# Gate one-hots shared out anew, an expert layer's first and last v products by token block, and output by halves

**Profile.** The page is one execution under the profiler, slowest core; times in us unless marked ns, Lnnn a source line. Parts: engine busy times, 40 slices in busy tenths (PEclk is TensorE's granted clock), DMA queues, the critical chain, the costliest instruction groups (busy, mean ns, idle before and its releaser), DMA issues.

```text
span 2367.0 us, 36092 instructions
## 1 busy us (share of the span) xinstructions
PE 2297.9 (97%) x12812; PEld 1956.4 (83%) x12812; DVE 1812.5 (77%) x3789; ACT 1020.1 (43%) x1571; POOL 298.3 (13%) x228
## 2 busy tenths in 40 slices
PE   8999999999999999999999998999999999999998
PEld 7877998598887888888888776888878888888886
DVE  5566886869998777777777767699987777777776
ACT  4643332141334445444444436423344444444444
POOL 0000000064860000000000000457700000000000
PEclk9999999999999999999999999999999999999999
DMA  7444897935116565666665551342165666666663
GB/s 262 172 161 173 333 340 290 423 114 167 56 47 212 170 193 189 189 191 190 191 188 193 210 179 37 107 166 67 30 220 161 189 192 188 193 188 193 188 193 125
DMA packets 97732, 430.08 MB, mean 182 GB/s; under 512 B 11232, under 2 KB 11872, under 8 KB 90720
## 3 DMA queue, kind: packets, MB, share of 16 engines
q1 hardware_dynamic: 97632, 428.75, 54.2%
HBM read 427.66 MB, written 1.05 MB: 181 GB/s over the span
## 4 chain that ended last, share of the span: by engine, by line
PE 79%; DVE 12%; DMA 2%; ACT 1%; issue 1%; SPq 0%; DVEq 0%; ACTq 0%; PEldq 0%
PE ps L521 43%; PE ps L918 16%; PE ps L921 8%; PE ps L874 4%; DVE HN L2033 4%; DVE HN L2031 3%; PE ps L566 2%; PE ps L638 2%; DMA arena<-in_ada 1%; PE ps L589 1%; PE ps L784 1%; DVE arena L2043 1%; PE ps L825 1%; DVE ring_rounded L2051 1%; PE ps L900 1%
## 5 line engine op out<-in xcount | busy, mean ns | idle before, releaser
L521 PE MATMUL ps<-ring_rounded 128*128 128x512 f32 x3072 | 744.3, 393 | 8.5 <-DVE ring_rounded L2051 8.1
L2051 DVE TENSOR_TENSOR ring_rounded<-ring,ring_rounded 128x1024 fp32r<-128x1024 f32 (+1 forms) x688 | 652.5, 960 | 129.9 <-ACT ring_rounded L1380 104.8
L521 PEld LDWEIGHTS ps<-ring_rounded 128*128 128x128 f32 x3072 | 561.6, 189 | 128.4 <-issue 15.5
L918 PE MATMUL ps<-HNHT_rounded,ring_rounded 128*128 128x512 f32 x1632 | 403.3, 389 | 0.0
L918 PEld LDWEIGHTS ps<-HNHT_rounded,ring_rounded 128*128 128x128 f32 x1632 | 306.2, 188 | 63.4
L1386 ACT ACTIVATE ring_rounded<-ring 128x1024 fp32r<-128x1024 f32 x202 | 214.3, 1061 | 237.1 <-PE ps L521 237.1
L521 PE MATMUL ps<-parts 128*128 128x256 f32 (+2 forms) x1216 | 265.3, 307 | 0.1
L921 PEld LDWEIGHTS ps<-HNHT_rounded,ring_rounded 128*128 128x128 f32 x1632 | 222.6, 190 | 15.9
L921 PE MATMUL ps<-HNHT_rounded,ring_rounded 128*128 128x256 f32 x1632 | 227.6, 282 | 0.0
L1377 ACT ACTIVATE ring<-ps 128x256 f32<-128x256 f32 x204 | 78.3, 384 | 336.0 <-PE ps L921 336.0
L2141 DVE TENSOR_TENSOR ring<-ps,ring 128x256 f32<-128x256 f32 x204 | 86.7, 425 | 166.1 <-ACT ring L1377 166.1
(11 more groups left out here) (278 smaller groups left out, 2781.6 us busy)
## 6 DMA issues: line engine op xcount, KB each, us to landing
ring<-in_experts_u SPq DMA_DIRECT2D x256, 512.0 KB, 3.5
ring<-in_experts_v SPq DMA_DIRECT2D x256, 512.0 KB, 3.5
ring<-in_stream SPq DMA_DIRECT2D x45, 2048.0 KB, 8.7
arena<-in_ada SPq DMA_DIRECT2D x96, 512.0 KB, 7.4
arena<-in_keys SPq DMA_DIRECT2D x2, 1024.0 KB, 13.9
ring<-in_stream SPq DMA_DIRECT2D x1, 1792.0 KB, 7.7
ring<-in_stream SPq DMA_DIRECT2D x1, 1664.0 KB, 8.6
ring<-in_stream SPq DMA_DIRECT2D x1, 1040.0 KB, 19.5
```

Of the source, the lines that this page charges most:

```text
L521: mm = pe.matmul(out_, p, q, start=(first and i == 0), stop=(last and i == 2))
L918: pe.matmul(r3(t, 2), exp_uh[:, j % 2, c], ht_both[:, :, k, :], start=(k == 0), stop=False)
L2051: return dve.tensor_tensor(dst, src, h.bitcast(F32), ALU.subtract)
```

**Starting point.**

| | before |
|---|---|
| median of 3 runs | 2367.09 us (2364.46 to 2370.37) |
| profiled execution, own time | 2368.8 us |
| its span in the profile | 2367.0 us |
| PE busy | 2297.9 us (97%) |
| PEld (weight loads) busy | 1956.4 us (83%) |
| DVE (VectorE) busy | 1812.5 us (77%) |
| ACT (ScalarE) busy | 1020.1 us (43%) |
| POOL (GpSimd) busy | 298.3 us (13%) |
| chain that ended last | PE 79%, DVE 12%, DMA 2% |
| of it, one-hots on DVE | L2033 4%, L2031 3% |

**Computes.**

```python
def peer(h, w_q, sub_keys, u_emb, v_emb):          # h: 256 tokens x 1024
    def block(x_t):
        q = jnp.einsum('td,dhk->thk', x_t, w_q).reshape(T, PEER_HEADS, 2, PEER_HALF)
        s = jnp.einsum('thpk,hpnk->thpn', q, sub_keys).astype(jnp.float32)
        sv, si = lax.top_k(s, K)
...
        fv, fpos = lax.top_k(cand, K)
        eidx = jnp.take_along_axis(cidx, fpos, axis=-1)
        gate = jax.nn.softmax(fv, axis=-1)
        u = u_emb[eidx]
        v = v_emb[eidx]
        act = jax.nn.gelu(jnp.einsum('thkd,td->thk', u, x_t).astype(jnp.float32), approximate=False)
        return jnp.einsum('thk,thkd->td', (gate * act).astype(x_t.dtype), v)
...
for l in range(DEPTH_2):
...
    x = x + g2 * peer(h, peer_w_q[l], peer_sub_keys[l], peer_u[l], peer_v[l])
return rmsnorm(x, final_norm)
```

**Modification.** In the gate stretch the third column one-hot of each group is made by ScalarE, as Relu(gate - gate x |key - column|) in two activations (`third_away`, `third_hot`). Seven of the 96 score steps that lay between the groups run before the first group, behind the transposes of the slots. VectorE makes the low part of the first v tile after its last one-hots and no longer inside the loop, then the split of the first token block of tile 0, whose v product TensorE makes before it waits for the last gates. ScalarE casts the second v tile inside its gate loop, and that tile's low part is kept in place.

At the end of a layer the scores of the last tile are made one v product earlier, and the v products of the last two tiles go by token block: both tiles for the first 128 tokens, then both for the others. The last tile uses other buffers for its scores and its high part. The output is stored in four transfers, one for each half row of a token block, each as soon as it is made.

```diff
--- before.py
+++ after.py
@@ -57,7 +57,8 @@
 POOL_GROUPS = 3
 PLAIN_HEADS = 2
 CHOICE_TILES, GATE_TILES = 14, 12
-AFTER_CHOICE, AFTER_EXP = 14, 11
+AHEAD = 7
+AFTER_EXP = 11
 FIRST, SPLIT_AT, G2_AT = 2, 14, 24
 EARLY = CHOICE_TILES + GATE_TILES
 LATE = TILES - EARLY
@@ -109,7 +110,8 @@
 
 def gate_steps(g):
 
-    every = range(GATE_TILES * KT * g // (T // GROUP), GATE_TILES * KT * (g + 1) // (T // GROUP))
+    left = GATE_TILES * KT - AHEAD
+    every = range(AHEAD + left * g // (T // GROUP), AHEAD + left * (g + 1) // (T // GROUP))
     return [(CHOICE_TILES + n, [s % KT for s in every if s // KT == n]) for n in sorted({s // KT for s in every})]
 
 
@@ -118,7 +120,7 @@
 
 def low_in_place(n):
 
-    return n == 0 or n >= EARLY - 2
+    return n < 2 or n >= EARLY - 2
 
 
 
@@ -490,6 +492,8 @@
         end_diag = arena[:, D:2 * D]
         g2_row = arena[:, 2 * D:3 * D]
         hot = hn_flat.rearrange("p (u a t n) -> p u a t n", u=2, a=2, t=GROUP)
+        key_away = r3(ring[:, 11 * D + 512:11 * D + 768], 2)
+        minus_gate = ring[:, 11 * D + 768:11 * D + 768 + T // GROUP]
         NG = T // GROUP
 
         def mod(l, i):
@@ -876,23 +880,24 @@
                     if KT - 1 in steps:
                         mm.then_inc(sem("expert_scored"), 1)
 
-                for n in range(AFTER_CHOICE):
+                for n in range(CHOICE_TILES):
                     early_scores(n, range(KT))
-                pe.wait_ge(sem("early_kept"), l * EARLY + AFTER_CHOICE)
+                pe.wait_ge(sem("early_kept"), l * EARLY + CHOICE_TILES)
                 pe.wait_ge(sem("chosen"), l + 1)
                 for b in range(NB):
                     t = claim((f"slots_{l}", b))
                     for a in range(3):
                         mm = pe.transpose(t[:, a * P:(a + 1) * P], chosen[:, a, b, :], ident)
                     publish(mm, (f"slots_{l}", b))
+                assert all(tile_no[(f"slots_{l}", b)] % 8 != 4 + CHOICE_TILES % 2 for b in range(NB))
+                early_scores(CHOICE_TILES, range(AHEAD))
                 for bank in range(8):
                     pe.wait_ge(sem(f"drained{bank}"), (len(tile_no) - 1 - bank) // 8 + 1)
-                for n in range(AFTER_CHOICE, CHOICE_TILES):
-                    early_scores(n, range(KT))
 
                 def gate_products(g):
                     u = g % 2
                     pe.wait_ge(sem("hot"), l * NG + g + 1)
+                    pe.wait_ge(sem("hot_third"), l * NG + g + 1)
                     pe.wait_ge(sem("hot_last"), l * NG + g + 1)
                     if g >= 2:
                         pe.wait_ge(sem("gates_kept"), l * NG + g - 1)
@@ -905,9 +910,6 @@
                     gate_products(g)
                     for n, steps in gate_steps(g):
                         early_scores(n, steps)
-                pe.wait_ge(sem("early_kept"), (l + 1) * EARLY)
-                pe.wait_ge(sem("gates_kept"), (l + 1) * NG)
-                pe.sem_inc(sem("expert_used"), 1)
 
                 def expert_scores(j, ready):
 
@@ -921,25 +923,36 @@
                         mm = pe.matmul(t[:, 0:T], exp_ul[:, j % E_SLOTS, c], ht_high[:, k, :], start=False, stop=(k == KT - 1))
                     mm.then_inc(sem("expert_scored"), 1)
 
-                def expert_values(j, ready, first=False, last=False, low=None):
+                def expert_values(j, ready, first=False, last=False, low=None, blocks=range(NB), used=True):
 
                     v_low = exp_vl[:, j % E_SLOTS] if low is None else low
+                    v_high = exp_uh[:, 0] if last else exp_vh[:, j % 2]
 
                     pe.wait_ge(sem("expert_gated"), ready)
                     pe.wait_ge(sem("expert_v"), ready)
-                    for b in range(NB):
+                    for b in blocks:
                         for half in range(2):
                             t, c = slice(b * P, (b + 1) * P), slice(half * 512, (half + 1) * 512)
                             mm = in_parts(ps[:, 2 * b + half, :], (act_h[:, j % 2, t], act_l[:, j % 2, t]),
-                                               (exp_vh[:, j % 2, c], v_low[:, c]), first, last)
+                                               (v_high[:, c], v_low[:, c]), first, last)
                             if last:
                                 mm.then_inc(sem("quarter_summed"), 1)
-                    if not last:
+                    if used and not last:
                         mm.then_inc(sem("expert_used"), 1)
+
+                pe.wait_ge(sem("first_block"), l + 1)
+                pe.wait_ge(sem("expert_v"), l * TILES + 1)
+                for half in range(2):
+                    c = slice(half * 512, (half + 1) * 512)
+                    in_parts(ps[:, half, :], (act_h[:, 0, 0:P], act_l[:, 0, 0:P]), (exp_vh[:, 0, c], exp_vl[:, 0, c]), True, False)
+                pe.wait_ge(sem("early_kept"), (l + 1) * EARLY)
+                pe.wait_ge(sem("gates_kept"), (l + 1) * NG)
+                pe.sem_inc(sem("expert_used"), 1)
 
                 base = l * TILES
                 for n in range(EARLY - 1):
-                    expert_values(n, base + n + 1, first=(n == 0), low=None if low_in_place(n) else exp_uh[:, n % 2])
+                    expert_values(n, base + n + 1, first=(n == 0), low=None if low_in_place(n) else exp_uh[:, n % 2],
+                                  blocks=range(n == 0, NB))
                     if n == G2_AT:
                         pe.wait_ge(sem("diag"), SPREADS[f"g2_{l}"] + 1)
                         for i in range(8):
@@ -954,10 +967,15 @@
                         n = EARLY + j
                         expert_scores(n + 1, i * STEP + (l * LATE + j + 2))
                         expert_values(n, i * STEP + (base + n + 1))
-                for n in range(EARLY + turns * STEP, TILES):
-                    if n + 1 < TILES:
-                        expert_scores(n + 1, l * LATE + n + 2 - EARLY)
-                    expert_values(n, base + n + 1, last=(n == TILES - 1))
+                for n in range(EARLY + turns * STEP, TILES - 2):
+                    expert_scores(n + 1, l * LATE + n + 2 - EARLY)
+                    if n == TILES - 3:
+                        pe.wait_ge(sem("expert_summed"), l * LATE + n + 1 - EARLY)
+                        expert_scores(n + 2, (l + 1) * LATE)
+                    expert_values(n, base + n + 1)
+                for b in range(NB):
+                    expert_values(TILES - 2, base + TILES - 1, blocks=(b,), used=(b == 1))
+                    expert_values(TILES - 1, base + TILES, last=True, blocks=(b,))
 
 
             turn_block("mix_0", 0)
@@ -1340,20 +1358,47 @@
                     keep_scores(n)
                 act.wait_ge(sem("slots"), 2 * l + 2)
 
+                def third_away(g):
+
+                    t = g * GROUP + 2
+                    if g >= 2:
+                        act.wait_ge(sem("hot_third"), l * NG + g - 1)
+                    act.activation(key_away[:, g % 2], iota, ACT.Abs, bias=slots_t[:, 1, t:t + 1], scale=-1.0).then_inc(sem("third_away"), 1)
+
+                def third_hot(g):
+
+                    t = g * GROUP + 2
+                    act.wait_ge(sem("third_away"), l * NG + g + 1)
+                    act.activation(hot[:, g % 2, 1, 2, :], key_away[:, g % 2], ACT.Relu, bias=slots_t[:, 2, t:t + 1],
+                                   scale=minus_gate[:, g:g + 1]).then_inc(sem("hot_third"), 1)
+
+                third_away(0)
+                step(act.activation(minus_gate, r3(slots_t[:, 2, :], NG)[:, :, 2], ACT.Copy, scale=-1.0))
+                third_away(1)
+                settle()
+                third_hot(0)
+                third_hot(1)
+                third_away(2)
                 for g in range(NG):
                     act.wait_ge(sem("gates_made"), l * NG + g + 1)
                     act.activation(gates[:, g * GROUP:(g + 1) * GROUP, :], r3(ps[:, 6 + g % 2, :], GROUP)[:, :, CHOICE_TILES:], ACT.Copy)\
                        .then_inc(sem("gates_stored"), 1)
+                    if g + 2 < NG:
+                        third_hot(g + 2)
+                    if g + 3 < NG:
+                        third_away(g + 3)
                     for n, steps in gate_steps(g):
                         if KT - 1 in steps:
                             keep_scores(n)
                     if g == NG - 6:
                         act.wait_ge(sem("expert_v0_arrived"), 16 * (l * len(range(0, TILES, E_SLOTS)) + 1))
                         act.activation(exp_vh[:, 0], exp_v[:, 0], ACT.Copy).then_inc(sem("v_high"), 1)
-                for n in range(1, EARLY + 1):
+                    if g == NG - 4:
+                        act.wait_ge(sem("expert_v1_arrived"), 16 * (l * len(range(1, TILES, E_SLOTS)) + 1))
+                        act.activation(exp_vh[:, 1], exp_v[:, 1], ACT.Copy).then_inc(sem("v_high"), 1)
+                for n in range(2, EARLY + 1):
```

(57 more changed lines are left out.)

**Effect.** Faster: a run takes 0.61% less time than it did.

The changed kernel takes 2353.77 us (median of 7 runs, 2348.55 to 2357.89), the kernel before 2367.09 us (2364.46 to 2370.37): 13.3 us less, ratio 0.9939, 95% interval 0.9927 to 0.9951. The profiled executions have spans of 2367.0 and 2352.0 us.

The account below looks back on a forecast made before the run. VectorE, full at 1.58 us a group, was taken as the bound, with about 1.46 after. Per layer 7 + 2 + 1 + 1.8 - 1 = 10.8 us, twice 21.6, plus tail 2.8: about 24 less, 2343 us, range 2334 to 2355.

Parts of the forecast that it names:

- The handover: After the gate groups: starting the first v product by block hides about 1.8 us a layer.
- the largest term of the sum: Steady gate groups: a group takes about 1.46 us, which gives 0.12 x 60 = 7 us a layer.
- VectorE was full: Steady part of the gate groups: VectorE has no idle time, 85.99 us of 86, 1.58 us a group.
- A group of 1.46 us, 7 us a layer: Steady gate groups: with VectorE about 1.30, TensorE 1.39, GpSimd 1.38 us, a group takes about 1.46, gaining 7 a layer.
- the wait of 1.04 us for the first v tile's low part: Gate loop: moving that low part out of the loop removes this wait, counted as 1 us a layer.
- Seven steps fewer in the groups: Gate groups: seven of 96 score steps moved ahead bring TensorE from 1.43 to about 1.39 us a group.
- Table loads for Abs and Relu on ScalarE: Rival, gate stretch: if no table is shared with Gelu, some 60 us over both layers, about 2403 us; no separate chance.
- A loop of TensorE, ScalarE and TensorE: Milder rival, gate groups: this new loop holds the group at 1.52 us; no separate chance given.
- The start at full clock: First gate groups: seven score steps fill TensorE's wait for the slots; near full clock, about 2 us gained a layer.
- ScalarE's two casts: Gate loop: two casts of v in ScalarE's fuller loop cost back about 1 us a layer.
- The end: Layer ends and program end: 0.52 us wait gone in both layers, last VectorE chain 1.9 us sooner; together about 2.8.
- the store by halves: End of the program: output by halves gives perhaps 0.4 us.

**Why the prediction was right in its direction and nearly twice too large in its gain.**

The prediction said 2343 us, 24 us less than before, with a range of 2334 to 2355. It came out 13.3 us less, at 2353.77 us: inside the range by 1.2 us, and two of the seven executions lay outside it. That it fell inside owes something to luck: the largest term of the sum was three times too large, and the range was just wide enough for it. Most of the others came out near their sizes.

**Main cause.** Each expert layer makes its gates in 64 groups: VectorE, GpSimd and now ScalarE write one-hot tiles, TensorE multiplies them (the gate products) and puts score steps of other tiles between the groups; the v products of the first tiles follow. The kernel got faster mainly because VectorE, which was full there (85.99 us of 86), no longer sets the pace of the groups nor the wait for the first v product, and because the clock stays up in the first groups. Of 15.0 us between the two profiled executions, 13.7 lie in these stretches: 6.2 in the groups from the fourth on, 3.6 in the handover to the v products, 3.5 in the first groups, 0.4 ahead of the first product. With the third one-hot alone back on VectorE the kernel took 2358.91 us, 5.1 more, and first to last product took 1.9 us more a layer. With no score steps ahead of the first group it took 2357.5 us; of these 3.7 us more its trace shows only 1.7, lost in one layer to a fall of the clock. The handover was not undone by itself; its 1.7 and 1.9 us are read from the traces.

**VectorE was full: right.** It was busy 85.99 us of 86, and its period was that of the groups. With the third one-hot put back it is full again (80.00 of 80) and first to last product takes 98.9 us instead of 97.0.

**A group of 1.46 us, 7 us a layer: wrong, and this is the step that failed.** The prediction took TensorE's own limit from its weight loads, 77.99 us busy of 86, 1.43 us a group, and 1.39 with fewer steps; the 1.46 was not worked out from these. But a gap between two weight loads is no free time while the matmuls go on. The kernel with all 96 steps among the groups shows the price with hardly a wait: groups of 1.32 us with one score step and of 1.76 with two, so 0.88 us for a group's products and 0.44 us a step. That is 0.88 + 1.5 x 0.44 = 1.54 us a group before, against 1.58 measured: not 0.12 us a group to be won, but 0.04, as long as no step leaves the groups. With 89 steps the limit is 0.88 + 1.39 x 0.44 = 1.49 us. Measured were 92.4 us for the 60 groups from the fourth on, 1.54 each, and 3.1 us a layer won. Of these 1.0 is the wait of 1.04 us for the first v tile's low part, which left the loop as predicted, so the groups themselves gave 2.1 us instead of 7.

**Seven steps fewer in the groups: given back.** They are 7 x 0.44 = 3.1 us of TensorE's time, but first to last product takes 97.0 us with them out of the groups and 97.1 with them in. With 1.5 steps a group, groups of 1.32 and 1.76 us alternate, and a pair takes 3.08 us. With fewer, two groups of 1.32 us (2.64 together) follow each other 14 times a layer, and there TensorE stands 0.36 us: there are two buffers, a one-hot can be written only when the products of the group before last are done, and from those products' first load to the next ones in that buffer pass 2.98 us (642.19 to 645.17). Of these GpSimd's one-hot starts after 1.37 us (643.56), works 1.38, and is followed 0.23 us later by the products. The prediction compared its 1.38 us with the period, as if only its throughput counted.

**Which producer holds that round trip stays partly open.** With GpSimd's one-hot left out (the fourth token's product taking the third's) first to last product took 94.6 us, with ScalarE's left out 94.7, so either of them ends 2.3 to 2.4 us of waiting a layer. A wait on a long satisfied semaphore in place of GpSimd's left it at 94.6 us, so it is not the number of TensorE's waits. In the changed kernel GpSimd's one-hot ends 0.23 us before the products that need it, VectorE's multiplication of earlier gates, which frees the PSUM bank, 0.30 us before, and ScalarE's one-hot 0.75 us before. Without ScalarE's one-hot the first of these distances is 0.07 us (643.33 to 643.40); without GpSimd's, the second is 0.12 us. So GpSimd's one-hot comes last and VectorE's multiplication close ahead of it, but what fills the 0.16 us between 0.07 and 0.23 was not found.

**The other ways that the prediction named.** Table loads for Abs and Relu on ScalarE would have made the kernel slower: both traces have 23 table loads, and none lies in the gate stretch. A loop of TensorE, ScalarE and TensorE was to hold the group at 1.52 us. The group came to 1.54, but with ScalarE's one-hot done 0.75 us before it is used the loop is not that one.

**The start at full clock: right, but not certain.** Score steps in TensorE's wait for the slots were to keep its clock up and give 2 us a layer. First to fourth product took 6.98 and 5.67 us before and 4.59 and 4.60 after, with a granted clock of 0.61 and 0.76 before and 1.00 after: 3.5 us in all, 4 predicted. Without the steps ahead an idle time of 2.92 us went with a fall of the clock in the second layer (5.95 us) and not in the first (4.30 us); VectorE had the lighter load in both, so it is the clock that makes the difference. With the steps ahead it fell in none of the twelve layers of six traces. The Trainium skill, page "TensorE: Matmul & The Clock Gate", section "Part 1: The HAM clock gate (the "warmup" mystery)", has the throttled clock as the default state that activity releases. The falls behind idle time agree with that (0.61 in the first layer before).

**The handover: right.** The first v product was to start by token block: 1.8 us a layer were predicted, 1.7 and 1.9 measured. The 1 us a layer that ScalarE's two casts were to cost is not seen in the trace: of the groups near them only the last takes longer than its like, 1.41 us instead of 1.32.

**The end: right in the trace, not resolved in the time.** The wait of 0.52 us ahead of the last tile's v product went, VectorE starts 1.3 us earlier against the end of the loads, the store by halves gave 0.9 us (0.4 predicted): 3.2 us in all from the two traces (0.5 + 0.5 + 2.2), 2.8 predicted. With the old order put back, the store by halves kept, the kernel took 2354.34 us, only 0.6 more than 2353.77, where the traces say 2.3; executions of one kernel scatter over 4 to 9 us, so this part of the gain is seen in the profile and not in the time.

**What the sum did not have.** In stretches that the change doesn't touch the changed kernel's profiled execution is 3.4 us longer, most of it where its granted clock fell and that of the kernel before did not; one fall the other way, late in the second layer, gave it back about 1.6 us. One of these falls came with every changed kernel: after the first layer the first projection ran for some microseconds at half clock (32 matmuls in 15.70 us instead of 14.00). The new end of a layer, which lengthens TensorE's idle time there from 1.90 to 3.37 us, is not the cause: with the old end put back the idle time was 1.11 us and the clock was at 0.50 again, already ahead of it. All seven kernels with the changed gate stretch showed it, the one trace of the kernel before did not; why stays open.

**What to carry to other kernels.**

Read TensorE's limit from how far apart work of one kind starts when nothing waits, not from the busy time of its weight loads: here they filled 77.99 of 86 us, 0.91, where by the prices of 0.88 and 0.44 us TensorE's own work (54.5 groups, 83 score steps) is 84.5 us, 0.98. The matmul column doesn't settle it either: it read 86.00 of 86 before and after, also in the changed kernel, where TensorE stands 0.36 us behind every pair of light groups. Before a step of work is taken off an engine that is all but the limit, ask what the second limit is: VectorE stood at 1.58 us a group, TensorE at 1.54, and the shift was worth little more than that difference. With two buffers compare the whole round trip with two periods, and spread filler work evenly, because two short periods in a row wait where a short and a long one do not.

**What the runs showed of the hardware.**

- A wait of TensorE on a semaphore that has long been reached costs nothing that can be measured: 94.60 us with one more per group, 94.6 without.
- The clock does not fall each time. The same idle time of 2.92 us ahead of the gate products went with 1.00 in one layer and with 0.76 (mean over 7 us) in the other. At the end of the first layer, with the old order put back, it was at 0.50 behind idle times of 1.78 and 0.51 us; behind idle times of 1.76 and 0.51 us the kernel before kept 1.00.
- Executions of one kernel differ with the mean granted clock: 2348.55 us at 0.998, 2357.89 us at 0.994.
- Abs, Relu, Copy and Gelu followed one another on ScalarE in the gate stretch with no table load between them (23 loads in the whole program before and after, none of them there); Relu to the one-hot took 0.48 us, Abs 0.39 us for 128x128.
